# The head loop of a gated DeltaNet layer: decays computed a head ahead, one table set for Ln and Exp, and filler matmuls issued one by one

**Profile.** The page is one execution under the profiler, slowest core; times in us unless marked ns, Lnnn a source line. Parts: engine busy times, 40 slices in busy tenths (PEclk is TensorE's granted clock), DMA queues, the critical chain, the costliest instruction groups (busy, mean ns, idle before and its releaser), DMA issues.

```text
span 1435.2 us, 20166 instructions
## 1 busy us (share of the span) xinstructions
PE 1399.5 (98%) x7042; PEld 1141.9 (80%) x7042; DVE 868.1 (60%) x1361; ACT 649.7 (45%) x1042; POOL 80.0 (6%) x92
## 2 busy tenths in 40 slices
PE   8999999999999999999999999999999999999997
PEld 7788788888788888888888776667688888888886
DVE  4766677666676666666424527777586666665226
ACT  4666566676334444444212235665424444443211
POOL 3000000000000000000002011111000000000002
PEclk9999999999999999999999999999999999999999
DMA  6212211121212333334322222121222333334231
GB/s 190 70 52 67 66 44 38 52 64 60 74 46 67 97 100 102 88 102 145 115 90 86 74 73 60 44 73 58 74 74 74 103 88 102 99 107 134 99 103 58
DMA packets 157726, 118.84 MB, mean 83 GB/s; under 512 B 5898, under 2 KB 145644, under 8 KB 157676
## 3 DMA queue, kind: packets, MB, share of 16 engines
q1 hardware_dynamic: 157676, 118.17, 27.4%
HBM read 116.04 MB, written 2.11 MB: 82 GB/s over the span
## 4 chain that ended last, share of the span: by engine, by line
PE 89%; DVE 7%; ACT 2%; issue 1%; DMA 1%; SPq 0%; DVEq 0%; ACTq 0%
PE bank L1613 16%; PE bank L1615 16%; PE bank L1614 15%; PE bank L1601 8%; PE bank L1603 8%; PE bank L1602 8%; PE bank L1672 4%; PE bank L1679 2%; PE bank L1987 1%; PE bank L1670 1%; PE bank L2005 1%; PE bank L1948 1%; PE bank L1579 1%; DVE w_lo L361 1%; DVE Tc L1137 1%
## 5 line engine op out<-in xcount | busy, mean ns | idle before, releaser
L1613 PE MATMUL bank<-x_hi,w_hi 128*128 128x512 f32 (+1 forms) x1160 | 459.7, 396 | 3.1 <-DVE x_lo L1026 2.0
L1615 PE MATMUL bank<-x_hi,w_lo 128*128 128x512 f32 (+1 forms) x1160 | 438.1, 378 | 0.0
L1614 PE MATMUL bank<-x_lo,w_hi 128*128 128x512 f32 (+1 forms) x1160 | 437.3, 377 | 0.0
L361 DVE TENSOR_TENSOR w_lo<-raw,w_hi 128x1024 fp32r<-128x1024 f32 x194 | 238.0, 1229 | 243.6 <-ACT w_hi L356 238.2
L356 ACT ACTIVATE w_hi<-raw 128x1024 fp32r<-128x1024 f32 x186 | 195.0, 1051 | 167.7 <-PE bank L1603 139.1
L1613 PEld LDWEIGHTS bank<-x_hi,w_hi 128*128 128x128 f32 x1160 | 219.4, 189 | 41.3 <-issue 4.1
L1615 PEld LDWEIGHTS bank<-x_hi,w_lo 128*128 128x128 f32 x1160 | 218.5, 188 | 41.2
L1614 PEld LDWEIGHTS bank<-x_lo,w_hi 128*128 128x128 f32 x1160 | 219.4, 189 | 35.9 <-issue 2.9
L1601 PE MATMUL bank<-w_hi,u_hi 128*128 128x512 f32 x416 | 164.7, 396 | 3.0 <-DVE w_lo L361 3.0
L1603 PE MATMUL bank<-w_hi,u_lo 128*128 128x512 f32 x416 | 162.5, 391 | 0.0
L1602 PE MATMUL bank<-w_lo,u_hi 128*128 128x512 f32 x416 | 162.4, 390 | 0.0
(11 more groups left out here) (292 smaller groups left out, 1791.5 us busy)
## 6 DMA issues: line engine op xcount, KB each, us to landing
raw<-in_ffn_w_up SPq DMA_DIRECT2D x88, 512.0 KB, 3.8
raw<-in_ffn_w_down SPq DMA_DIRECT2D x44, 512.0 KB, 3.2
raw<-in_gdn_w_in SPq DMA_DIRECT2D x32, 512.0 KB, 4.1
raw<-in_diff_w_in SPq DMA_DIRECT2D x24, 512.0 KB, 3.7
raw<-in_gdn_w_out SPq DMA_DIRECT2D x8, 512.0 KB, 3.2
raw<-in_diff_w_out SPq DMA_DIRECT2D x8, 512.0 KB, 3.3
x_tok<-in_x SPq DMA_DIRECT2D x4, 512.0 KB, 5.9
ROW<-decay_rows SPq DMA_DIRECT2D x8, 256.0 KB, 3.1
```

What stands on the lines that cost most here:

```text
L361: nc.vector.tensor_tensor(w_lo[:, s, :], raw[:, (base + r) % RAW, :], w_hi[:, s, :].bitcast(F32), ALU.subtract).then_inc(lo_ready, 1)
L1613: nc.tensor.matmul(out, hi, x_hi[:, k, cols], start=(k == 0), stop=False)
L1614: nc.tensor.matmul(out, hi, x_lo[:, k, cols], start=False, stop=False)
L1615: ins = nc.tensor.matmul(out, lo, x_hi[:, k, cols], start=False, stop=last)
```

**Starting point.**

| | us |
|---|---|
| median of 3 runs | 1435.14 |
| the profiled execution, first to last instruction (span) | 1435.2 |
| TensorE busy in it | 1399.5 |
| VectorE busy | 868.1 |
| ScalarE busy | 649.7 |
| GpSimd busy | 80.0 |

**Reference program.**

```
def gated_deltanet(x, w_in, conv_w, a_log, dt_bias, norm_w, w_out):
    h = x @ w_in                                    # q, k, v, gate: 4 x 1024 columns
    qkv = jax.nn.silu(causal_dwconv(qkv, conv_w))   # width 4
    q, k = l2_norm(q), l2_norm(k)                   # x * rsqrt(sum x^2 + eps)
    g = -exp(a_log) * softplus(a + dt_bias)         # log decay per token and head
    o = gated_delta_rule_chunked(q, k, v, g, beta)
    o = rms_norm(o, norm_w) * jax.nn.silu(gate)
    return o.reshape(B, T, GDN_V) @ w_out

# inside gated_delta_rule_chunked, per head and chunk
    decay = exp(where(causal, gc_i - gc_j, -inf))
    low = where(strict, (kb @ k.T) * decay, 0)      # solved: (I + low) u = v beta, (I + low) w = kb exp(gc)
    attn_intra = where(causal, (q @ k.T) * decay, 0)
    v_new = u_i - w_i @ S
    o = q_i @ S + a_i @ v_new
    S = S * exp(gl) + k_i.T @ v_new
```

**Change tried.** It touches the DeltaNet mixer alone.

- Decays: ScalarE makes head h+1's differences in head h, behind the gate, and their exponentials at head h's end, in pieces (`decay`, `decay_rows`). They count on a semaphore of their own, `decayed`.
- Table sets: ahead of the first Ln of a head an instruction asks for the set that has both Ln and Exp, and all Ln and Exp of the head stand behind it. In a head there are two ACT_TABLE_LOADs where three were.
- Norms of q and k: the Exp follows its Ln at once. VectorE multiplies by them (`norm`) before v's taps, which have semaphores of their own (`in_v_act`, `in_v_dve`).
- Output: VectorE multiplies by gate and norm weight first, straight from PSUM (`gated`), and by 1/rms later, in the next head ahead of `solve` (`normed`). The halves (`out_hi`, `out_lo`) move to two places in the level steps.
- Orders: on VectorE v's product "Rv" moves from the first level to the third, weight splits and taps change places, and split 10 moves behind the state loop. On ScalarE splits, Silu, squares and taps move by a place or two.
- TensorE: `fill(n)` counts single products, so that a gap can get 1, 2, 4 or 5 of them. There are still 96 a head, in new portions, and in the state loop some stand between "v" and the wait for the state. In the last head the filler is the output projection, by an unchanged list of triples; a triple is issued when the count of single products passes three times its place. The portions in products, with what stands between them (the same for every head but the last):

The core of the diff:

```diff
...
+            def decay(h, e, i):
+
+                act.wait_ge(diff_act, 2 * h + i + 1)
+                dst = (DD, DT)[i][e]
+                nc.scalar.activation(dst[:, :, :], dst[:, :, :], ACT.Exp, scale=-1.0).then_inc(decayed, 1)
+            def decay_rows(h, e):
                 for n in range(NT):
                     ins = nc.scalar.activation(ER[e][:, n, :], ROW[e][:, n, :], ACT.Exp, bias=gmid[:, n, ds(h, 1)])
+                ins.then_inc(decayed, 1)
+
+            def ln_exp_set():
+
+                nc.scalar.preload_act_table_set("natural_log_exp_and_others")
...
                     split_hi(act, C_GDN_IN, h, 7)
                     gate(h + 1, 1 - e)
+                    differences(h + 1, 1 - e)
+                else:
+                    hold_hi(act, C_GDN_OUT + WS, (d_dve, D_DVE0 + h * DVE_N))
+                copied(LEVELS[0])
+                if more:
+                    split_hi(act, C_GDN_IN, h, 8)
                     tap(h + 1, 1)
...
                 copied(LEVELS[2])
                 if more:
+                    silu(h + 1, 1 - e, 1)
                     squared(h + 1, 1 - e, 0)
-                    square_hi(h + 1, 0)
-                    if isinstance(h, int) and h == HEADS - 2:
-                        differences(h + 1, 1 - e)
                 else:
                     hold_hi(act, C_GDN_OUT + WS + 2, (o_dve, O_N * h))
                 copied(LEVELS[3])
...
+                values(1)
+                if more:
+                    square_hi(h + 1, 1)
+                    ln_exp_set()
+                values(2)
+                if more:
+                    split_hi(act, C_GDN_IN, h, 10)
+                    norm_ln(h + 1, 1 - e, 0)
+                values(3)
+                if more:
+                    norm_exp(h + 1, 0)
+                    norm_ln(h + 1, 1 - e, 1)
+                    norm_exp(h + 1, 1)
                 pe("o")
                 nc.scalar.activation(PB[e][:, :, :].rearrange("p n t -> p (n t)"), X(e, 2)[:, :],
                                      ACT.Square).then_inc(d_act, 1)
                 if more:
+                    decay(h + 1, 1 - e, 0)
                     tap(h + 1, 3)
+                    decay(h + 1, 1 - e, 1)
                 rms = LT[e][:, :, :].rearrange("p n t -> p (n t)")
                 pe("ms")
                 nc.scalar.activation(rms, X(e, 0)[:, :], ACT.Ln, bias=bias_rms).then_inc(d_act, 1)
...
+                if more:
+                    decay_rows(h + 1, 1 - e)
...
+            def norm(h, e, i):
+                dve.wait_ge(in_act, 1 + IA_N * h + IA["qk"[i] + " exp"])
+                x = (qT, kT)[i][e]
+                nc.vector.scalar_tensor_tensor(x[:, :], sq_qk[i][:, :], P ** -0.5 if i == 0 else 1.0, x[:, :],
+                                               ALU.mult, ALU.mult).then_inc(in_dve, 1)
...
+                dve.wait_ge(d_act, 1 + h * ACT_N + ACT_AT["sq"])
+                nc.vector.scalar_tensor_tensor(TM[e][:, :, :].rearrange("p n t -> p (n t)"), X(e, 2)[:, :], gdn_nw,
+                                               gT[e][:, :], ALU.mult, ALU.mult).then_inc(o_dve, 1)
...
+                dve.wait_ge(d_act, 1 + h * ACT_N + ACT_AT["rms"])
+                dve.wait_ge(o_dve, O_N * h + O_AT["o1"])
+                nc.vector.tensor_tensor(TM[e][:, :, :], TM[e][:, :, :], LT[e][:, :, :], ALU.mult).then_inc(o_dve, 1)
...
+                if not first:
+                    normed(h - 1, 1 - e)
...
+                added(0)
                 if more:
                     split_lo(dve, C_GDN_IN, h, 7)
+                else:
+                    out_hi(h - 1, 1 - e)
+                    out_lo(h - 1, 1 - e)
+                masked(1)
+                if more:
                     tap(h + 1, 1, 0)
-                added(0)
-                pe("vt")
-                nc.vector.tensor_tensor(RV[e][:, :, :], v3(X(1 - e, 2)), bc(beta), ALU.mult).then_inc(d_dve, 1)
-                if not more:
-                    halves_out(h - 1, 1 - e)
-                masked(1)
+                    if not first:
+                        out_hi(h - 1, 1 - e)
+                added(1)
                 if more:
...
+                    if not first:
+                        out_lo(h - 1, 1 - e)
...
                 masked(2)
-                if more:
-                    split_lo(dve, C_GDN_IN, h, 8)
+                pe("vt")
+                nc.vector.tensor_tensor(RV[e][:, :, :], v3(X(1 - e, 2)), bc(beta), ALU.mult).then_inc(d_dve, 1)
...
                 added(2)
                 if more:
+                    split_lo(dve, C_GDN_IN, h, 8)
+                masked(3)
-                    split_lo(dve, C_GDN_IN, h, 9)
-                masked(3)
                 added(3)
-                if not more:
-                    hold_lo(dve, C_GDN_OUT + 7)
                 if more:
...
                     if more and n == 1:
                         square_lo(h + 1, 1)
                 if more:
+                    split_lo(dve, C_GDN_IN, h, 10)
+                    norm(h + 1, 1 - e, 0)
+                    norm(h + 1, 1 - e, 1)
+                gated(h, e)
+                if more:
                     for j in range(3):
                         tap(h + 1, 3, j)
-                    norms(h + 1, 1 - e)
-                if not (isinstance(h, int) and h == HEADS - 2):
-                    gated(h, e)
-                    halves_out(h, e)
+                else:
+                    normed(h, e)
+                    out_hi(h, e)
+                    out_lo(h, e)
...
-                    block_products(r % 2, r, k, k == KT - 1)
+                    w, x = ((w_hi, x_hi), (w_hi, x_lo), (w_lo, x_hi))[i]
+                    last = (k, i) == (KT - 1, 2)
+                    ins = nc.tensor.matmul(bank[r % 2][:, :], w[:, r, k * P:(k + 1) * P], x[:, k, :],
+                                           start=(k, i) == (0, 0), stop=last)
...
-                fill(0, 7)
+                fill(6)
                 pe.wait_ge(in_dve, 1 + ID_N * h + ID["k norm"])
                 four(0, cols(kT), cols(kT))
                 four(1, cols(kT), cols(qT))
                 four(2, cols(kT), None, turn=True)
-                fill(7, 9)
...
+                fill(20)
+                act("LT")
+                dve("T0")
+                four(0, at(LT), at(TM))
+                dve("A")
+                four(1, at(TM), None, turn=True)
+                fill(4)
+                pe.wait_ge(in_v_act, VA_N * h + VA["silu"])
+                for n in range(NT):
+                    ins = nc.tensor.transpose(X(1 - e, 2)[:, n * P:(n + 1) * P], vT[e][:, n * P:(n + 1) * P], ident[:, :])
+                ins.then_inc(d_pe, 1)
+                fill(1)
+                dve("P8")
+                act("TT8")
+                part(1, TT, PB, 8, 0)
+                fill(6)
+                dve("T8")
...
                 if more:
                     square_sum(h + 1, 1 - e, 0)
-                fill(p, p + 1)
-                p += 1
-                dve(f"TT{LEVELS[-1]}")
+                fill(2)
+                dve("TT64")
                 S, V = S_V[e][:, 0, :], S_V[e][:, 1, :]
                 for n in range(NT):
...
                     ins = nc.tensor.matmul(X(e, 1)[:, c], TT[e][:, n, :], RV[e][:, n, :], start=True, stop=(n == 0))
                     if n > 0:
+                        fill((2, 2, 1)[n - 1])
+                        if n == 1:
+                            act("w")
                         dve(f"S{n - 1}")
                         ins = nc.tensor.matmul(X(e, 1)[:, c], WN[e][:, n, :], S, start=False, stop=True)
                     ins.then_inc(d_pe, 1)
                     if n == 0:
                         four(0, at(RW), at(TT))
-                        fill(p, p + 1)
-                        p += 1
-                        act("w")
+                        fill(3)
...
```

246 lines of the change are left out of this document (112 added, 134 removed).

**Predicted.** TensorE, busy 1399.5 of 1435.2 us, was taken as the bound, so only its gaps could be won. Heads 1 to 6 9.0, head 0 -0.8, last head 2.4: 10.6 us won, 1424.6 us; range 1420 to 1430.

**After the run.** Run time went down by 0.71%.

| | before | after |
|---|---|---|
| median of four runs each, us | 1436.05 | 1424.74 |
| lowest to highest | 1434.94 to 1438.47 | 1424.03 to 1425.88 |
| profiled execution, span | 1435.2 | 1422.8 |
| TensorE / VectorE / ScalarE busy | 1399.5 / 868.1 / 649.7 | 1388.1 / 871.8 / 635.8 |

The ratio of the runs is 0.9929, with a 95% interval from 0.9915 to 0.9943. The prediction was 1424.6 us. The changed kernel's profiled execution took 1424.49 us, 1.7 more than its span.

A forecast was written before the change was run, and what follows sets the result against it.

The forecast's parts named there:

- Level steps: Waits at T0, part16, part32 and part64 get more products as cover; 1.34 us a head won, 0.05 left at part64.
- S0: TensorE's wait for VectorE's state copy in the state loop: gone with two products ahead, 0.43 us a head won.
- w: State loop wait for ScalarE's copy: keeps three products and keeps waiting; its new order may save up to 0.15, taken as 0.
- ms: TensorE's wait for ScalarE's square: 0.5 us instead of 0.16, 0.35 lost; bounds 0 to 0.7.
- The chain behind the square: Square's end to L: 4.3 us against TensorE's 5.1 to lt, 0.8 spare, cost 0; rival of it being late, chance 0.04.
- An ordinary head: Heads 1 to 6: each wins 1.42 by the listed waits, taken as 1.5 us; 9.0 us together.
- Head 0: First head: loses at its start, wins some back later, ends 0.8 us later; bounds 0 to 2.
- the step that priced the wait alone: First head's start: 4.3 us of work still to do at lt, which starts 1.5 earlier; net 2.8 us late.
- The last head: Final head: 0.7 won at T0's 1.6 wait, 1.5 elsewhere and 0.2 at the square; 2.4 us, bounds 1 to 3.5.
- The sum: Whole kernel: 9.0 - 0.8 + 2.4 = 10.6 us off the span and the median of 1435.14.
- The clock: Rival: TensorE with fewer gaps is granted a lower clock; 23 us of it would eat the gain; chance 0.01.
- The drain: The skill page's extra 1380 ns per table switch, making v2's copy late: about 0.5 us a head, 7 us won instead.

The follow-up runs named there:

- Two experiments that lengthen it: Changed kernel with the rms multiplication right behind the gate's: 1435.07 us; changed kernel with the next head's decay differences between square and decay Exp: 1437.59 us.

**Why the prediction was right.**

- **Level steps**, 1.34: the waits at T0, part16, part32 and part64 are gone, also the 0.05 that was to stay at part64. The portions make it, as the old ones bring 0.38 back at T0.
- **S0**, 0.43: gone. **w**, taken at 0: won 0.16 by the order of the waits; 0.15 was its bound.
- **ms**, wait 0.5: measured 0.47.
- **The chain behind the square**, 0.8 to spare: L ends 0.69 to 0.79 us ahead of lt in heads 1 to 5, and in head 6, where its row above ends at 307.70, 0.90. Two experiments that lengthen it lose about what was forecast.
- **An ordinary head**, 1.5 won: 1.44. A term was missing and is small: bc waits 0.16 with 0.085 inside, on average, because the change brought QD onto Lb (42.34 to 42.09 without it).
- **Head 0**, ends 0.8 later: read from the spans, 0.78; on the common mark, 1.95. This term was mis-sized, by the step that priced the wait alone. The lower clock behind it costs 0.35 + 0.26 + 3 x 0.20 + 0.10 = 1.3 us over lt and five products, and the later start of the other profiled execution, 1.16, covered it. Its own bound was 2.
- **The last head**, 2.4: 2.70, and the parts differ more than the sum. T0 waits for nothing (the product before it starts at 358.51, T0 at 358.73), where 0.7 of the 1.6 was forecast as won; in exchange the next level waits 0.52 for VectorE's sum.
- **The sum**, 10.6: 8.6 + 2.7 - 1.95 = 9.4 in the loop. The medians of four runs lie 11.3 apart, while the forecast counted from 1435.14. The rest is within what start and end of single runs differ by, and the clock goes with it: the nineteen runs of the kernel before beside the first experiments took 1432.4 to 1435.9 us where the mean granted clock was 0.996 or 0.997 and 1436.6 to 1439.0 where it was 0.994. That the time came out within 0.2 us is luck on top of the mechanism.
- **The clock**, 0.01 as a rival: its premise, that no slice before shows the lower level, is true of the row and not of the kernel. A slice is 35.9 us there, and the kernel before has three stretches of some 3 us at 1.2 GHz behind its loop, near 795, 857 and 1014 us. The change brought one into head 0, at a price of 1.3 us; that is far from the 23 us that would eat the gain.
- **The drain** of a change of set, weighed at 0.5 a head: not seen.

**What to carry to other kernels.**

Where one engine is the bound, a new order on the other engines wins nothing by itself. It sets independent work free, and that work has to be put in front of the waits, one by one. Price a wait with what follows it: a few us of idle TensorE can bring a stretch at half the clock. Before moving an instruction of VectorE or GpSimd, look at what runs on the other at that time and whether both read two operands from SBUF. And before a few microseconds are put down to a change, look whether the profile has a low stretch of the clock there that another run of the same code doesn't have.
